# The fourth channel block of a depthwise convolution on GpSimd, and the first unit of the memory keys as split products

## The chip, the cores and the metric

One core of one Trainium2 chip runs the whole program in one launch. The metric is the device time of one execution in microseconds (us), as the median of several runs. Engines: PE is TensorE, DVE is VectorE, ACT is ScalarE, POOL is GpSimd and SP is SyncE, whose queue issues most DMAs.

## The reference, cut to what matters

Two transformer blocks on 256 tokens of width 1024, in float32. The change lies in the first block, in its mixer and in the projection of the memory keys that follows it:

```python
def conformer_conv(u, b_glu, w_dw, b_dw, ln_g, ln_b):
    u = u + b_glu
    a, gate = jnp.split(u, 2, axis=-1)
    z = a * jax.nn.sigmoid(gate)
    zp = jnp.pad(z, ((0, 0), (CONV_WIDTH - 1, 0), (0, 0)))
    z = lax.conv_general_dilated(zp, w_dw[:, None, :], ..., feature_group_count=D_CONV) + b_dw
    z = layernorm(z, ln_g, ln_b)
    return jax.nn.silu(z)

# memory_cross_attention
kv = mem_n @ w_mkv
k, v = jnp.split(kv, 2, axis=-1)
```

The convolution is causal and depthwise: 31 taps on 512 channels, each channel by itself. `mem_n` is 256 normalized memory rows of width 1024, and `w_mkv` is 1024 x 2048: its first 1024 columns give keys. After the mixer and the memory attention comes a mixture of 32 experts, then the second block.

## The kernel before, in words

Each engine has its own instruction stream, written out by hand, and semaphores order the streams against each other. The order of the Python calls in a stream is the order of its instructions; nothing is rearranged.

**Weights.** The weight matrices are cut into units of 1024 x 512, which SP loads in order into four ring slots (`load`, L3029). A slot is loaded again when PE has filled the last bank of the unit that was in it (`unit_last_fill`). The first units are, in order: `conv_g`, `conv_a`, `q`, `k`, `v`, `mem_kv0` to `mem_kv3`, `out0`, `out1` and so on; `mem_kv0` and `mem_kv1` give the memory keys, `mem_kv2` and `mem_kv3` the values.

**Two ways to multiply.** A plain unit goes through PE as float32 (`feature_major`, L610; its matmuls have the line L618). A split unit goes through as three products of reduced-precision halves (high x high, rest x high, high x rest; `split_feature_major`, L655, matmuls at L667; `token_steps`, L696, at L704). For a split unit ACT first casts the weights to their high part, half a unit at a time (`split_high`, L2519, L2543), and DVE subtracts it from the weights, which gives the rest (`split_rest`, L1633, L1638). The high part has one buffer for each half, shared by all units of the stage: ACT may cast half h of the next unit only when PE has used half h of this one. PE waits for `mixer_rest_ready` ahead of each half (L647). Units of the stage `mixer` (L411) are `q`, `k`, `v`, `mem_kv1`, `mem_kv2`, `mem_kv3`; `mem_kv0` is plain.

**The convolution.** The 512 channels lie as four blocks of 128 partitions x 256 tokens. When `conv_g` and `conv_a` have come out of PE, `gated_channels` (L1710) forms z and tap 0 (L1718) for two blocks at a time. `convolve` (L1720) then adds one tap of one block for each DVE instruction (L1724, 128 x 256, two SBUF inputs: the shifted z and the running sum). These calls stand between the subtractions of `split_rest` in DVE's stream, dealt out by hand (L1731 to L1769). 

**What follows.** DVE's stream goes on with the row maxima for the attention's softmax (`softmax`, L1612, L1622), and ACT's with the exponentials. PE's stream is: `q` and `k`, the transposes of the memory, `v`, `mem_kv0` (L939), `mem_kv1` (L940), the scores of the attention with the first half of `mem_kv2` between them, a wait for `conv_ready` and the channel sums of the convolution's layernorm (`channel_sums`, L952), the second half of `mem_kv2`, the transposes of the probabilities, and the rest of the block. The experts' weights are loaded by SP at marks that PE passes (`first_piece`, `first_half`, L3133 to L3158).

**POOL** issues five small DMAs at the start (L2998 to L3002) and then waits for an event in the experts' stage (L3004); it computes nothing.

Of the kernel before, what the change touches and what calls it, by code (L numbers as in the profile page):

```python
# [196 lines left out]
def two_blocks_kernel(nc, d, const_cols, out):  # L197
    ctx = ExitStack()
    with ctx:
# [28 lines left out]
        busiest = sb("busiest", [P, 1], I32)  # L228
        ps = ctx.enter_context(nc.psum_tensor("ps", [P, BANKS, 512], F32))
# [181 lines left out]
        split_stages = {"mixer": ["q", "k", "v"] + [f"mem_kv{c}" for c in range(1, 4)],  # L411
# [156 lines left out]
        with nc.Block() as block:  # L568

            @block.tensor  # L570
            def _(pe):
# [367 lines left out]
                feature_major("mem_kv0", "mem_k0", memT)  # L939
# [15 lines left out]
                pe.wait_ge(sem("conv_ready"), 1)  # L955
                channel_sums("conv_mean", conv)
# [603 lines left out]
            def _(dve):  # L1560
# [149 lines left out]
                def gated_channels(f):  # L1710
                    drained_by(dve, f"conv_g{f}")
                    bank = filled_by(dve, f"conv_a{f}")
                    for cb in (2 * f, 2 * f + 1):
                        ins = V.scalar_tensor_tensor(out=z[:, cb, TAPS - 1:ZW], in0=bank[:, (cb % 2) * T:(cb % 2) * T + T],
                                                     scalar=col("b_glu", cb), in1=glu[:, cb, :], op0=ALU.add, op1=ALU.mult)
                    drain(ins, f"conv_a{f}", wait=True)
                    for cb in (2 * f, 2 * f + 1):
                        step(V.tensor_scalar(conv[:, cb, :], z[:, cb, 0:T], tap(0, cb), col("b_dw", cb), ALU.mult, ALU.add), wait=False)  # L1718

                def convolve(taps, blocks=range(4)):  # L1720
                    for w in taps:
                        for cb in blocks:
                            dve.wait_ge(sem("dve_step"), counts["dve_step"] - len(blocks) + 1)
                            ins = V.scalar_tensor_tensor(out=conv[:, cb, :], in0=z[:, cb, w:w + T], scalar=tap(w, cb),  # L1724
                                                         in1=conv[:, cb, :], op0=ALU.mult, op1=ALU.add)
                            step(ins, "conv_ready" if w == TAPS - 1 and cb == 3 else "dve_step", wait=False)
# [25 lines left out]
                convolve(range(13, 15))  # L1752
# [28 lines left out]
                split_rest("mixer", 5, 0)  # L1781
# [19 lines left out]
                split_rest("mixer", 5, 1)  # L1801
# [159 lines left out]
                for t in range(TT):  # L1961
                    tops, one, two = stat(44 + 8 * t, 8), route_scratch(t)(96, EXPERTS), route_scratch(t)(128, EXPERTS)
                    step(V.tensor_tensor(two, chosen[:, t, :], one, ALU.subtract))
                    dve.wait_ge(sem("route_exp"), 2 * t + 2)
# [125 lines left out]
                dve.wait_ge(sem("lb_exp"), 2)  # L2090
# [16 lines left out]
                for c in range(2):  # L2107
                    for f in range(2):
                        at = (4 * c + 2 * f) * T
                        dve.wait_ge(sem("hq_sigmoid"), 2 * c + f + 1)  # L2110
                        step(V.scalar_tensor_tensor(out=hq[:, at:at + 512], in0=hq[:, at:at + 512], scalar=P ** -0.5, in1=hx[0][:, at:at + 512],
                                                    op0=ALU.mult, op1=ALU.mult), wait=False)
# [6 lines left out]
                dve.wait_ge(sem("hf_sigmoid"), 4)  # L2119
# [6 lines left out]
                dve.wait_ge(sem("log_forget"), 1)  # L2126
# [206 lines left out]
                for t in range(TT):  # L2333
                    live = cmp_p[:, t, :, 0:N_CMP]
                    dve.wait_ge(sem("cmp_exp_ready"), t + 1)
# [134 lines left out]
            def _(act):  # L2470
# [161 lines left out]
                split_high("mixer", 5, 0)  # L2632
                for blk in blocks1:
                    probs_turned(blk, range(0, HEADS * blk["nk"] // P // 4, 2))
                split_high("mixer", 5, 1)
# [86 lines left out]
                for t in range(TT):  # L2722
                    tops = stat(44 + 8 * t, 8)
                    act.wait_ge(sem("choice_shift_ready"), 2 * t + 2)
                    step(S.activation(stat(504, 4), logits[:, t, 0:4], ACT.Exp, bias=tops[:, 1:2], accum_out=tops[:, 5:6]), "route_exp")
                    step(S.activation(tops[:, 4:5], tops[:, 4:5], ACT.Exp), "route_exp")
# [55 lines left out]
                step(S.activation(e0, e0, ACT.Exp), "lb_exp", wait=False)  # L2782
                step(S.activation(e1, e1, ACT.Exp), "lb_exp")
# [4 lines left out]
                for c in range(2):  # L2788
                    split_high("proj", 3, c)
                    for f in range(2):  # L2790
                        at = (4 * c + 2 * f) * T
                        drained_by(act, f"hq{c}{f}")
                        step(S.activation(hx[0][:, at:at + 512], hq[:, at:at + 512], ACT.Sigmoid), "hq_sigmoid", wait=False)
                for c in range(2):
                    split_high("proj", 4, c)
                    for f in range(2):
                        at = (4 * c + 2 * f) * T
                        drained_by(act, f"hf{c}{f}")
                        step(S.activation(hb[:, at:at + 512], hb[:, at:at + 512], ACT.Sigmoid), "hf_sigmoid", wait=False)
# [24 lines left out]
                step(S.activation(hx[0], hb, ACT.Ln), "log_forget")  # L2824
# [55 lines left out]
                for t in range(TT):  # L2880
                    act.wait_ge(sem("cmp_shifted"), t + 1)
                    live = cmp_p[:, t, :, 0:N_CMP]
                    step(S.activation(live, live, ACT.Exp), "cmp_exp_ready", wait=False)
# [111 lines left out]
            def _(pool):  # L2995
                pool.wait_ge(sem("mem_landed"), 16)
                with nc.allow_non_contiguous_dma("small weights, read once"):
# [4 lines left out]
                    pool.dma_start(route_b[:, 4:36], d["b_route_expert"][0].rearrange("g e -> (g e)").partition_broadcast(P)).then_inc(sem("route_landed"), 16)  # L3002

# [216 lines left out]
```

## Time and profile before

| what | value |
| --- | --- |
| median of 3 runs | 1236.5 us (1236.13 to 1236.99) |
| the profiled execution, its own time | 1236.69 us |
| its span in the trace | 1234.9 us |
| PE busy | 1082.8 us (88%) |
| DVE busy | 615.0 us (50%) |
| ACT busy | 468.6 us (38%) |
| POOL busy | 9.2 us (1%), 19 instructions |

The span runs from the first to the last instruction on the core; 1.8 us of the execution's time lie around it. A busy share is a mean over stages that have different limits, so the table says only where to look; the stage of the change is read from its own windows and from the chain of waits. In a timeline a merged row has its first start, the time it covers, and the number of instructions (x); instructions of one engine overlap in part, so the spacing of starts is what one more of them costs.

### The profile page before, as it was taken

What the parts mean: (1) busy time and instruction counts of PE and PEld (TensorE: products, weight loads), DVE (VectorE), ACT (ScalarE), POOL (GpSimd) and SP (SyncE); (2) the same over time, 40 slices, a digit from 0 to 9 for tenths busy, and PEclk for the clock granted to TensorE, in tenths of its full rate; (3) what the DMA queues carried; (4) which work ended last, traced back from release to release, by engine and by line L of the source; (5) the groups of instructions that cost most, each with busy time, mean ns of one, the idle gap of its engine ahead of it and who ended that gap; (6) DMA issues with size and microseconds to landing.
All of it is one profiled execution on the core that took longest, in us unless ns stands there. A gap on an engine that the chain in (4) does not pass through costs nothing.

```text
span 1234.9 us, 17308 instructions
## 1 busy us (share of the span) xinstructions
PE 1082.8 (88%) x7415; PEld 783.4 (63%) x7415; DVE 615.0 (50%) x993; ACT 468.6 (38%) x716; POOL 9.2 (1%) x19
## 2 busy tenths in 40 slices
PE   9999999997675666575758999999999999999998
PEld 8987898733131122131315987878887688888886
DVE  6998756410000000000004698987578666775476
ACT  7436624310000000000004566646487634554353
POOL 0000000000000000000000100000000000000000
PEclk9999999999788788787879999999999999999999
DMA  9643494799999999999998454454544164455430
GB/s 379 222 168 112 191 375 191 299 424 436 429 430 431 430 431 429 427 434 425 437 420 360 162 176 167 154 163 162 205 157 185 39 237 178 163 195 204 171 137 35
DMA packets 23727, 332.49 MB, mean 269 GB/s; under 512 B 2768, under 2 KB 3168, under 8 KB 5088
## 3 DMA queue, kind: packets, MB, share of 16 engines
q1 hardware_dynamic: 22592, 328.16, 66.7%
q0 software_dynamic: 1056, 3.18, 0.8%
q8 instruction: 61, 1.00, 0.3%
q14 instruction: 18, 0.15, 0.0%
HBM read 330.28 MB, written 1.05 MB: 268 GB/s over the span
## 4 chain that ended last, share of the span: by engine, by line
PE 67%; DMA 18%; DVE 5%; ACT 5%; another core or an unknown queue 3%; issue 2%; DVEq 0%; SPq 0%; ACTq 0%
DMA homes<-in_w_up 14%; PE ps L704 11%; PE ps L767 9%; PE ps L1509 7%; PE ps L1130 7%; PE ps L667 7%; PE ps L686 4%; DMA homes<-in_w_down 4%; PE ps L1158 3%; PE ps L688 2%; PE ps L916 2%; PE ps L798 2%; PE ps L1101 2%; ACT arena L2510 1%
## 5 line engine op out<-in xcount | busy, mean ns | idle before, releaser
L1130 PE MATMUL ps<-homes,arena 128*32 128x512 f32 x1024 | 157.0, 773 | 91.0 <-DMA homes<-in_w_up 50.0
L1638 DVE TENSOR_TENSOR parts<-ring,parts 128x2048 fp32r<-128x2048 f32 x70 | 160.0, 2291 | 71.1 <-ACT parts L2543 70.5
L704 PE MATMUL ps<-parts 128*128 128x512 f32 x768 | 181.2, 393 | 2.3 <-DVE parts L1638 2.2
L2543 ACT CAST parts<-ring 128x2048 fp32r<-128x2048 f32 x70 | 133.2, 1906 | 122.4 <-PE ps L667 36.8
L2001 DVE TENSOR_TENSOR arena<-arena,ps 128x512 f32<-128x512 f32 x8 | 5.5, 688 | 335.5 <-PE ps L1130 335.5
L1130 PEld LDWEIGHTS ps<-homes,arena 128*32 128x32 f32 x1024 | 39.1, 136 | 206.5 <-issue 112.9
L704 PEld LDWEIGHTS ps<-parts 128*128 128x128 f32 x768 | 142.4, 188 | 34.5 <-issue 4.7
L767 PE MATMUL ps<-parts 128*128 128x512 f32 (+1 forms) x504 | 113.3, 382 | 0.3 <-DVE parts L1645 0.3
L767 PEld LDWEIGHTS ps<-parts 128*128 128x128 f32 x504 | 90.5, 188 | 20.6 <-issue 3.2
L1509 PE MATMUL ps<-parts 128*128 128x512 f32 x384 | 87.3, 389 | 0.0
L1158 PE MATMUL ps<-homes,arena 128*32 128x512 f32 x512 | 64.7, 648 | 22.8 <-DMA homes<-in_w_down 19.7
L667 PE MATMUL ps<-parts 128*128 128x256 f32 x672 | 82.1, 284 | 0.0
L1509 PEld LDWEIGHTS ps<-parts 128*128 128x128 f32 x384 | 72.0, 188 | 14.9
L667 PEld LDWEIGHTS ps<-parts 128*128 128x128 f32 x672 | 81.2, 192 | 0.1
L686 PE MATMUL ps<-x_parts,parts 128*128 128x512 f32 x224 | 79.3, 399 | 0.0
L2736 ACT COPY arena<-ps 128x512 f32<-128x512 f32 x8 | 4.7, 586 | 156.1 <-PE ps L1139 156.1
L688 PE MATMUL ps<-x_parts,parts 128*128 128x256 f32 x224 | 62.9, 281 | 0.0
L1158 PEld LDWEIGHTS ps<-homes,arena 128*32 128x32 f32 x512 | 18.9, 117 | 61.7 <-issue 56.8
L2734 ACT ACTIVATE arena<-ps 128x512 f32<-128x512 f32 x8 | 4.8, 598 | 133.8 <-PE ps L1130 133.8
L1645 DVE TENSOR_TENSOR parts<-ring,parts 128x2048 fp32r<-128x2048 f32 x22 | 50.0, 2288 | 10.2 <-ACT parts L2549 10.1
L686 PEld LDWEIGHTS ps<-x_parts,parts 128*128 128x128 f32 x224 | 42.1, 188 | 10.5
L1724 DVE SCALAR_TENSOR_TENSOR arena<-arena,cols 128x256 f32<-128x256 f32 x120 | 48.4, 479 | 0.0
(412 smaller groups left out, 1407.5 us busy)
## 6 DMA issues: line engine op xcount, KB each, us to landing
ring<-in_units SPq DMA_DIRECT2D x35, 2048.0 KB, 7.9
homes<-in_w_up SPq DMA_DIRECT2D x13, 4096.0 KB, 45.1
homes<-in_w_gate SPq DMA_DIRECT2D x11, 4096.0 KB, 43.1
ring<-in_units SPq DMA_DIRECT2D x37, 1024.0 KB, 5.3
homes<-in_w_down SPq DMA_DIRECT2D x9, 4096.0 KB, 44.8
homes<-in_w_down SPq DMA_DIRECT2D x6, 2048.0 KB, 29.2
homes<-in_w_gate SPq DMA_DIRECT2D x5, 2048.0 KB, 12.7
spare<-in_units SPq DMA_DIRECT2D x5, 2048.0 KB, 8.7
```

The costliest lines, as they stand in the source:

```text
L667: mm = nc.tensor.matmul(banks[f][:, half * T:half * T + T], w[:, k, at:at + P], v[:, 4 * h + k, :], start=h + half + k + n == 0, stop=h + ...
L686: nc.tensor.matmul(banks[j].rearrange("p (s q) -> p s q", s=2), w[:, k, cut], x_both[:, 4 * h + k, :, :], start=h + k == 0, stop=False)
L688: mm = nc.tensor.matmul(banks[j][:, 0:T], w_rest[:, k, cut], x_high[:, 4 * h + k, :], start=False, stop=h == 1 and k == 3)
L704: mm = nc.tensor.matmul(banks[t], v[:, 4 * h + k, t * P:t * P + P], w[:, k, :], start=h + k + n == 0, stop=h == 1 and k == 3 and n == 2)
L767: mm = nc.tensor.matmul(bank, a, b[:, j, cut], start=k + n == 0, stop=k == KT - 1 and n == 2)
L1130: mm = nc.tensor.matmul(ps[e * CAP:e * CAP + CAP, bank, :], picked[:, 2 * u + k, e * CAP:e * CAP + CAP], w(e, k), start=u + k == 0, stop=u ...
L1158: mm = nc.tensor.matmul(ps[e * CAP:e * CAP + CAP, down_banks[c], :], hiddenT[:, 2 * u + k, e * CAP:e * CAP + CAP], w(e, k), start=u + k == ...
L1509: mm = nc.tensor.matmul(tiles[t], v[:, 4 * h + k, t * P:t * P + P], w[:, k, :], start=k4 + h + k + n == 0, stop=k4 == 3 and h == 1 and k = ...
L1638: step(V.tensor_tensor(rest_half(name, h), split_half(name, h), w_high[stage][h].bitcast(F32), ALU.subtract), f"{stage}_rest_ready", wait= ...
L1645: step(V.tensor_tensor(rest_half(name, h), split_half(name, h), pair_high[stage][2 * c + h].bitcast(F32), ALU.subtract), "pair_rest_ready" ...
L1724: ins = V.scalar_tensor_tensor(out=conv[:, cb, :], in0=z[:, cb, w:w + T], scalar=tap(w, cb), in1=conv[:, cb, :], op0=ALU.mult, op1=ALU.add)
L2543: step(S.copy(w_high[stage][h], split_half(name, h)), f"{stage}_high_ready", wait=False)
```

## The change

It does four things.

1. The fourth block (cb 3) leaves DVE. POOL computes it: tap 0 with one instruction, then for each of the other 30 taps a product into a scratch tile and an addition to the running sum, each behind a semaphore of the one before. PE waits for `conv_block_ready` of all 31 ahead of the channel sums, after its wait for `conv_ready`.
2. `mem_kv0` becomes a split unit, the fourth of the stage `mixer`. ACT gets two more casts and DVE two more subtractions.
3. The taps of blocks 0 to 2 are dealt out anew. Block 2 runs ten taps behind blocks 0 and 1, so one call may have three, or at its end only one instruction for each n. ACT casts the two halves of `mem_kv1` and `mem_kv2` ahead of copying out the keys of the unit before.
4. Six semaphores of later stages are folded into others (for example `route_exp`, `lb_exp` and `cmp_exp_ready` into `exp_ready`), with the counts adjusted; the same instructions signal and wait.

The diff without the renamed semaphores:

```diff
+        side_term = sb("side_term", [P, 1, T])
...
-        split_stages = {"mixer": ["q", "k", "v"] + [f"mem_kv{c}" for c in range(1, 4)],
+        split_stages = {"mixer": ["q", "k", "v"] + [f"mem_kv{c}" for c in range(4)],
...
                 pe.wait_ge(sem("x_rest_ready"), 2)
-                feature_major("mem_kv0", "mem_k0", memT)
+                split_feature_major("mem_kv0", "mem_k0", mem_high, mem_rest)
...
                 pe.wait_ge(sem("conv_ready"), 1)
+                pe.wait_ge(sem("conv_block_ready"), TAPS)
                 channel_sums("conv_mean", conv)
...
+                        if cb < 3:
+                            step(V.tensor_scalar(conv[:, cb, :], z[:, cb, 0:T], tap(0, cb), col("b_dw", cb), ALU.mult, ALU.add), wait=False)
...
-                def convolve(taps, blocks=range(4)):
-                    for w in taps:
-                        for cb in blocks:
+                def convolve(taps):
+                    for n in taps:
+                        blocks = [(cb, w) for cb, w in ((0, n), (1, n), (2, n - 10)) if 0 < w < TAPS]
+                        for cb, w in blocks:
                             dve.wait_ge(sem("dve_step"), counts["dve_step"] - len(blocks) + 1)
...
-                convolve(range(1, 11), range(2))
+                convolve(range(1, 11))
                 gated_channels(1)
-                convolve(range(1, 4), range(2, 4))
+                convolve(range(11, 13))
                 split_rest("mixer", 1, 0)
-                convolve(range(4, 8), range(2, 4))
+                convolve(range(13, 16))
                 split_rest("mixer", 1, 1)
-                convolve(range(8, 11), range(2, 4))
+                convolve(range(16, 18))
                 split_rest("mixer", 2, 0)
-                convolve(range(11, 13))
+                convolve(range(18, 20))
                 turned("memT", memT, "mem_norm_g")
                 split_rest("mixer", 2, 1)
...
-                convolve(range(13, 15))
+                convolve(range(20, 22))
+                split_rest("mixer", 3, 0)
                 dve.wait_ge(sem("forget_log"), 1)
...
-                split_rest("mixer", 3, 0)
-                convolve(range(15, 17))
+                convolve(range(22, 24))
                 split_rest("mixer", 3, 1)
-                convolve(range(17, 27))
+                convolve(range(24, 27))
                 split_rest("mixer", 4, 0)
-                convolve(range(27, 30))
+                convolve(range(27, 29))
                 split_rest("mixer", 4, 1)
-                convolve(range(30, TAPS))
+                convolve(range(29, 34))
+                split_rest("mixer", 5, 0)
+                convolve(range(34, TAPS + 10))
+                split_rest("mixer", 5, 1)
                 softmax(blocks1[0])
...
                 act.wait_ge(sem("key_bias_ready"), 2)
-                memory_keys(0)
-                for h in range(2):
-                    split_high("mixer", 4, h)
-                memory_keys(1)
+                for c in range(2):
+                    for h in range(2):
+                        split_high("mixer", 4 + c, h)
+                    memory_keys(c)
...
+                block, side_conv = z[:, 3, :], conv[:, 3, :]
+                drained_by(pool, "conv_a1")
+                nc.gpsimd.tensor_scalar(side_conv, block[:, 0:T], tap(0, 3), col("b_dw", 3), ALU.mult, ALU.add).then_inc(sem("conv_block_ready"), 1)
+                for w in range(1, TAPS):
+                    pool.wait_ge(sem("conv_block_ready"), w)
+                    nc.gpsimd.tensor_scalar(side_term[:, 0, :], block[:, w:w + T], tap(w, 3), None, ALU.mult).then_inc(sem("conv_term_ready"), 1)
+                    pool.wait_ge(sem("conv_term_ready"), w)
+                    nc.gpsimd.tensor_tensor(side_conv, side_conv, side_term[:, 0, :], ALU.add).then_inc(sem("conv_block_ready"), 1)
```

## Rows read from the trace of the kernel before

**Rows 1.** The chain that ended last, 60 to 150 us: start, us, what.

```profile
63.28 9.75 PE ps L704 x42
73.03 13.81 PE ps L618 x64
86.84 11.51 PE ps L667 x96
98.35 0.42 PE ps L821 x4
...
112.34 1.73 PE ps L952 x8
```

**Rows 2.** The same chain, 215 to 310 us.

```profile
243.29 13.99 PE ps L1130 x128
257.29 0.01 issue
257.30 32.02 DMA homes<-in_w_up
```

**Rows 3.** Busy time by stage: window, its us, then each engine, PEclk, DMA share, GB/s.

```profile
core 0: us, PE busy (x) PEld busy (x) DVE busy (x) ACT busy (x) POOL busy (x), PEclk, DMA share, GB/s
41.00:73.00 32.00, 31.96 (x228) 28.53 (x227) 30.87 (x56) 19.14 (x20) 0.00 (x0) 1.00 0.40 146
73.00:98.00 25.00, 25.00 (x160) 23.34 (x159) 25.00 (x51) 5.49 (x5) 0.00 (x0) 1.00 0.47 168
```

**Rows 4.** The same view, two stretches around the last marks before the experts.

```profile
219.00:225.00 6.00, 6.00 (x33) 5.04 (x32) 1.52 (x4) 2.80 (x5) 0.00 (x0) 1.00 0.50 175
230.00:236.00 6.00, 5.86 (x39) 4.94 (x38) 2.00 (x7) 1.31 (x3) 0.00 (x0) 1.00 0.97 389
```

**Rows 5.** DVE's instruction groups, 40.6 to 106.7 us: xcount, busy us, mean ns, idle before.

```profile
L1724 DVE SCALAR_TENSOR_TENSOR arena<-arena,cols 128x256 f32<-128x256 f32 x100 | 40.3, 480 | 0.0
L1638 DVE TENSOR_TENSOR parts<-ring,parts 128x2048 fp32r<-128x2048 f32 x8 | 18.3, 2286 | 0.9 <-ACT parts L2543 0.9
```

**Rows 6.** DVE's timeline, 39 to 108 us: start, us, engine, line, operation.

```profile
40.66 0.74 DVE L1718 TENSOR_SCALAR arena<-arena,cols 128x256 f32<-128x256 f32 x2
41.32 2.46 DVE L1724 SCALAR_TENSOR_TENSOR arena<-arena,cols 128x256 f32<-128x256 f32 x6
...
64.23 0.28 DVE L1747 TENSOR_SCALAR arena<-arena 8x256 f32<-8x256 f32 x1
64.55 0.41 DVE L1748 TENSOR_TENSOR arena<-arena 8x256 f32<-8x256 f32 x1
...
65.31 2.29 DVE L1751 TENSOR_TENSOR parts<-arena,parts 128x2048 fp32r<-128x2048 f32 x1
...
70.69 0.41 DVE L1754 TENSOR_TENSOR arena<-arena 8x256 f32<-8x256 f32 x1
...
72.47 2.29 DVE L1638 TENSOR_TENSOR parts<-ring,parts 128x2048 fp32r<-128x2048 f32 x1
...
77.85 2.28 DVE L1638 TENSOR_TENSOR parts<-ring,parts 128x2048 fp32r<-128x2048 f32 x1
80.05 15.92 DVE L1724 SCALAR_TENSOR_TENSOR arena<-arena,cols 128x256 f32<-128x256 f32 x40
95.89 2.29 DVE L1638 TENSOR_TENSOR parts<-ring,parts 128x2048 fp32r<-128x2048 f32 x1
...
106.63 0.28 DVE L1622 CUSTOM_DVE_ANT_0 arena<-ps,consts 128x128 f32<-128x128 f32 x1
```

**Rows 7.** ACT's casts of weights in its timeline, 57 to 105 us; idle before in brackets.

```profile
67.84 1.91 ACT L2543 CAST parts<-ring 128x2048 fp32r<-128x2048 f32 x1
...
73.12 1.91 ACT L2543 CAST parts<-ring 128x2048 fp32r<-128x2048 f32 x1 [2.17 <-PE ps L704]
...
92.68 1.91 ACT L2543 CAST parts<-ring 128x2048 fp32r<-128x2048 f32 x1 [5.22 <-PE ps L667]
```

**Rows 8.** DVE's timeline after 80 us: its last wait for scores, and its slowest 128x256.

```profile
111.48 0.42 DVE L1622 CUSTOM_DVE_ANT_0 arena<-ps,consts 128x256 f32<-128x256 f32 x1 [1.37 <-PE ps L829]
...
132.91 1.75 DVE L1804 RECIPROCAL arena<-arena 128x256 f32<-128x256 f32 x1 [1.15 <-ACT arena L2643]
```

**Rows 9.** POOL's timeline: its first DMA issues, and the next one after them.

```profile
20.03 0.68 POOL L2998 DMA_DIRECT2D forget_w<-in_narrow  x1 [19.58 <-DMA arena<-in_mem]
20.70 0.52 POOL L2999 DMA_DIRECT2D forget_b<-in_b_forget  x1
...
636.39 0.54 POOL L3005 DMA_DIRECT2D arena<-in_final_g  x1 [613.56 <-PE ps L1130]
```

**Rows 10.** DVE's timeline, 12 to 24 us: what ran beside the first issues.

```profile
14.91 6.69 DVE L1699 TENSOR_TENSOR parts<-ring,parts 128x2048 fp32r<-128x2048 f32 x3
```

More of the change, by code:

```diff
@@ L1725, in convolve @@
                                                          in1=conv[:, cb, :], op0=ALU.mult, op1=ALU.add)
-                            step(ins, "conv_ready" if w == TAPS - 1 and cb == 3 else "dve_step", wait=False)
+                            step(ins, "conv_ready" if w == TAPS - 1 and cb == 2 else "dve_step", wait=False)
                 gated_channels(0)
@@ L1780, in _ @@
                     probs_turned(blk)
-                split_rest("mixer", 5, 0)
+                split_rest("mixer", 6, 0)
                 def attn1_weighed(blk):
@@ L1800, in _ @@
                 attn1_weighed(blocks1[1])
-                split_rest("mixer", 5, 1)
+                split_rest("mixer", 6, 1)
                 attn1_factor(1)
@@ L2117, in _ @@
                     split_rest("proj", 4, c)
[L2119 removed]
+                dve.wait_ge(sem("sigmoid_ready"), 8)
                 for h in range(HG_HEADS):
@@ L2724, in _ @@
                     act.wait_ge(sem("choice_shift_ready"), 2 * t + 2)
-                    step(S.activation(stat(504, 4), logits[:, t, 0:4], ACT.Exp, bias=tops[:, 1:2], accum_out=tops[:, 5:6]), "route_exp")
-                    step(S.activation(tops[:, 4:5], tops[:, 4:5], ACT.Exp), "route_exp")
+                    step(S.activation(stat(504, 4), logits[:, t, 0:4], ACT.Exp, bias=tops[:, 1:2], accum_out=tops[:, 5:6]), "exp_ready")
+                    step(S.activation(tops[:, 4:5], tops[:, 4:5], ACT.Exp), "exp_ready")
                 def expert_quad(tag, n):
@@ L2781, in _ @@
                 act.wait_ge(sem("lb_ready"), 1)
-                step(S.activation(e0, e0, ACT.Exp), "lb_exp", wait=False)
-                step(S.activation(e1, e1, ACT.Exp), "lb_exp")
+                step(S.activation(e0, e0, ACT.Exp), "exp_ready", wait=False)
+                step(S.activation(e1, e1, ACT.Exp), "exp_ready")
                 split_high("proj", 2, 1)
@@ L2792, in _ @@
                         drained_by(act, f"hq{c}{f}")
-                        step(S.activation(hx[0][:, at:at + 512], hq[:, at:at + 512], ACT.Sigmoid), "hq_sigmoid", wait=False)
+                        step(S.activation(hx[0][:, at:at + 512], hq[:, at:at + 512], ACT.Sigmoid), "sigmoid_ready", wait=False)
                 for c in range(2):
@@ L2798, in _ @@
                         drained_by(act, f"hf{c}{f}")
-                        step(S.activation(hb[:, at:at + 512], hb[:, at:at + 512], ACT.Sigmoid), "hf_sigmoid", wait=False)
+                        step(S.activation(hb[:, at:at + 512], hb[:, at:at + 512], ACT.Sigmoid), "sigmoid_ready", wait=False)
                 def projection(u):
@@ L2823, in _ @@
                 act.wait_ge(sem("forget2_ready"), HG_HEADS)
-                step(S.activation(hx[0], hb, ACT.Ln), "log_forget")
+                step(S.activation(hx[0], hb, ACT.Ln), "forget_log")
                 projection(4)
@@ L2882, in _ @@
                     live = cmp_p[:, t, :, 0:N_CMP]
-                    step(S.activation(live, live, ACT.Exp), "cmp_exp_ready", wait=False)
+                    step(S.activation(live, live, ACT.Exp), "exp_ready", wait=False)
                 filled_by(act, "cmpS1")
```

15 lines of the change are left out of this document (7 added, 8 removed).

## The prediction, made before the changed kernel was run

> **What bounds the kernel now.** I read the chain of waits first, because a small edit only counts where it lies on that chain. From the last transposes of the mixer to the experts the chain is PE nearly without a break: the values, 64 plain matmuls of mem_kv0 for 13.81 us, 96 split ones of mem_kv1 for 11.51 us, the scores, the channel sums at 112.34 us [rows 1]. So the reader should see PE as the engine that sets the end of this stage. The busy time by stage says what stands close behind it: from 41 to 73 us DVE is busy 30.87 of 32 us, from 73 to 98 us all 25, while ACT is busy 19.14 and 5.49 us and POOL not at all; the granted clock is 1.00, so the higher level of 2.4 GHz [rows 3]. DVE has no room, and what fills it is 100 taps at 480 ns each and eight subtractions of 2286 ns [rows 5]. Then the question is whether a gain here reaches the end. The experts' stage waits for weights from 257.30 us on [rows 2], and a DMA-bound stage can swallow an earlier start. But the transfers that fill it are released by marks that PE passes: the DMA share is 0.50 at 219 to 225 us and 0.97 only at 230 to 236 us [rows 4]. If PE comes sooner, the DMAs begin sooner by as much, and I pass the gain on one to one.
>
> **PE.** mem_kv0 turns from 64 plain matmuls into 96 split ones of the size of mem_kv1's. That is 13.81 less 11.51, so 2.30 us less on the chain [rows 1]. SP's one load behind it (out0, released when mem_kv0's last bank is filled) is released sooner by the same.
>
> **DVE.** A tap costs the spacing of starts: 40 between 80.05 and 95.89 us, 0.396 each; a subtraction costs 80.05 less 77.85, 2.20 us [rows 6]. Removed: 30 taps (11.9 us) and one tap 0 (0.33 us, half of the 0.66 between 40.66 and 41.32). Added: two subtractions (4.4 us), and a wait for the previous instruction in the ten calls that hold block 2 alone. Where DVE waits for itself, a 0.28 us instruction is followed 0.32 us later [rows 6], so 0.04 over its length; ten taps at 0.52 instead of 0.396 are 1.2 us. In all DVE has 6.6 us less to do. That buys nothing by itself, since DVE is not on the chain; it only pays for the new subtractions, if they come in time. I follow DVE from the subtraction at 65.31 us [rows 6], ahead of which it has 27 taps instead of 28 since the fourth block's input was ready:
> - First half of mem_kv0: 65.31 + 2.2 + 6 taps (2.4) = 69.9; ACT's cast ends at 67.84 + 1.91 = 69.75 [rows 7]; ready at 72.1, PE wants it at 73.03 [rows 1]. 0.9 us to spare.
> - Second half: the scan and its neighbours (1.78 us, 70.69 to 72.47), 6 taps, subtraction: 78.5. The cast ends at 75.0 [rows 7]; PE wants it after half the unit, 73.03 + 5.76 = 78.8. 0.3 us to spare.
> - mem_kv1: 9 taps and a subtraction, 84.3 against 84.54; then 6 taps and one, 88.9 against 90.3. 0.2 and 1.4 us to spare.
> - mem_kv2: 9 taps, three of them alone (3.9), subtraction: 95.0 against 96.1; 7 taps alone (3.6), subtraction: 100.8, wanted near 109.
> So PE is fed, but by tenths of a us. I take the cost as 0 and keep 0 to 0.5 us. After that DVE is early: it came to the softmax at 106.63 us [rows 6] and comes now at 100.8, before PE has the scores. At its end it already waited 1.37 us for them at 111.48 us [rows 8], so the softmax goes with PE.
>
> **ACT.** Two more casts, 3.8 us, at places where it idles (5.49 of 25 us busy [rows 3]); casting ahead of copying out the keys holds two banks a little longer, which PE wants again only with the second block's scores. Cost 0, covered by the 5.22 us that ACT waited ahead of its cast at 92.68 us [rows 7]. If that cover were gone, one cast (1.91 us) would go ahead of the exponentials. The semaphores that are folded change no instruction: 0.
>
> **POOL.** 61 instructions of 128 x 256, in a chain, from about 40.7 us (behind z's last write) to the channel sums, which PE would reach at 112.34 - 2.3 = 110.0 us [rows 1]. Its queue is empty there: the issues near 20 us are past and the next is at 636.39 us [rows 9]. No row shows POOL computing. From below I take DVE's 0.396 us for such a tap, 61 of which end at 65 us; from above the slowest instruction of this shape in the trace, the 1.75 us reciprocal [rows 8], which ends at 147.5 us. I take 0.8 us, twice DVE's tap and nearer to it because these are the same arithmetic, with a wait each: the end is at 89.5 us, 20 us early. POOL costs nothing as long as an instruction stays below 69.3 / 61 = 1.14 us. The Trainium skill has one price (GPSIMD Engine Reference, "Elementwise — side-by-side cycle accounting"): an addition of 2048 columns takes 4497 ns, so 0.56 us for 256 would be an estimate by that page; the sum would stay as it is.
>
> **What POOL does to DVE** is the one cost with both ends far apart. The nearest rows are the issues at 20.03 and 20.70 us, beside DVE's subtractions with two SBUF inputs: 0.68 and 0.52 us, against 0.54 with DVE idle at 636.39 us [rows 9], while the three subtractions took 6.69 us, 2.23 each, and are no longer than later ones of 2286 ns [rows 5, 10]. Neither felt the other. I take 0, the value of the only rows that show the two together, and nothing excludes a cost: an issue reads no tile. The other end is below, as a rival.
>
> **The sum.** The profiled execution took 1236.69 us, 1.8 us of it outside the span. 1236.69 - 2.30 = 1234.4, and as it is 0.2 us above the median of 1236.5, that becomes 1234.2. Its own range is 1233.6 to 1235.2 (0.5 us of late subtractions, and some tenths either way where a shifted start meets other transfers). 0.2% of 1236.5 is 2.5 us, about what a measurement can tell: the gain is just under it.
>
> **Rivals.**
> 1. *POOL and DVE take turns at one read port*: slower. A tap's elements stream in 2.20 / 8 = 0.275 us of its 0.396, so DVE has 0.12 us between two taps in which another engine costs it nothing. If POOL reads as fast as DVE and bars DVE's second input while it does, a product (one operand) costs DVE 0.275 - 0.12 = 0.16 us and an addition (two, through one port) 0.55 - 0.12 = 0.43 us: 31 x 0.16 + 30 x 0.43 = 17.9 us. If additions are no worse than products it is 9.8 us. POOL fits at most one instruction between two of DVE, and DVE has some 66 until the first half of mem_kv1, so about three quarters, 7 to 13 us, fall where only 0.2 to 0.9 us are to spare, and PE waits for the subtractions. It decides from 0.3 + 2.3 = 2.6 us on, 0.04 us for each of POOL's instructions. Time: 1234.2 + 13 = 1247, from 1241 to 1252. For it: every tap and subtraction has two SBUF inputs, and DVE has no idle time. Against it: rows 9 and 10, as far as they go. The Trainium skill speaks for this one (SBUF — State Buffer, "Who interferes with whom"): DVE with two SBUF inputs and a GpSimd instruction that reads SBUF exclude each other, the second waits until the first is finished. By that rule the time would be this rival's; no run here shows it yet.
> 2. *POOL is too slow*: at 1.75 us it ends at 147.5 us and PE stands at the channel sums for 37 us, 1272. It decides at 1.14 us. Against it: twice DVE's price leaves 20 us.
> 3. *The gain is given back*: POOL costs DVE a little, or the new halves come a little late, 1 to 4 us in all. Same time, 1234.8 to 1238.5. For it: margins of 0.2 and 0.3 us.
>
> **How the numbers follow.** The forecast has 0.42, rival 1 0.36, rival 2 0.08, rival 3 0.14. The forecast's own middle is 0.2 us short of the bound, so of its 0.42 I count 0.2 as faster and 0.22 as same. Rival 3 gives 0.12 to same and 0.02 to slower. Slower: 0.36 + 0.08 + 0.02 = 0.46. No single case beats the forecast, but slower as a whole is likelier than either of the others. The range runs from 1233.5 to 1252, which leaves out rival 2 and what lies beyond rival 1's end.
>
> **What would show it.** Right: the chain has 11.5 us for 96 matmuls of mem_kv0, no idle PE ahead of any half, taps still 0.40 us apart while POOL runs, POOL's last addition well ahead of 110 us, and the experts' first wait near 255 us. Wrong: taps spaced 0.5 us or more between 41 and 100 us and PE idle ahead of L667 until a subtraction (rival 1); PE idle ahead of L952 until POOL (rival 2). If PE is fed and the time still is not 2 us lower, passing the gain through the experts' transfers was the wrong step.

## The result, and the profile after

The changed kernel takes 1248.57 us (median of 6 runs, 1247.76 to 1249.08), the kernel before 1236.36 us in the same comparison. The ratio is 1.0095, with a 95% interval of 1.0084 to 1.0106: slower by 12.2 us (10.4 to 13.1), where 2.3 us faster was forecast. It is what rival 1 gave (1247, from 1241 to 1252). The profiled execution took 1247.76 us with a span of 1246.0 us.

The busy time of the whole span, from the page of the changed kernel:

```profile
PE 1081.6 (87%) x7447; PEld 786.1 (63%) x7447; DVE 626.9 (50%) x964; ACT 472.1 (38%) x718; POOL 83.2 (7%) x80
```

DVE was to have 6.6 us less to do and is busy 11.9 us longer than the 615.0 us of before. So its instructions have become longer. By stage (columns as in [rows 3]; the two last windows lie inside the first two):

```profile
41.00:73.00 32.00, 30.21 (x214) 27.25 (x213) 31.86 (x40) 17.45 (x19) 29.82 (x25) 0.95 0.42 152
73.00:98.00 25.00, 18.77 (x121) 17.41 (x121) 24.87 (x31) 8.84 (x8) 23.18 (x21) 0.91 0.36 120
55.00:65.00 10.00, 10.00 (x81) 9.25 (x80) 10.00 (x16) 3.34 (x5) 9.27 (x9) 0.83 0.20 44
80.00:88.00 8.00, 6.91 (x46) 6.70 (x45) 7.90 (x11) 0.98 (x1) 7.37 (x8) 0.80 0.45 191
```

Against [rows 3] PE has lost 6.2 of 25 us in the second window, DVE is nearly full in both, and POOL is nearly full as well. The granted clock, 1.00 before, is 0.80 to 0.95. PE's timeline names what it waits for; these are its waits from 50 us to the scores:

```profile
54.66 7.49 PE L668 MATMUL ps<-parts 128*128 128x256 f32 x48 [1.76 <-DVE parts L1640]
79.44 7.47 PE L668 MATMUL ps<-parts 128*128 128x256 f32 x48 [2.59 <-DVE parts L1640]
88.04 6.02 PE L668 MATMUL ps<-parts 128*128 128x256 f32 x48 [1.14 <-DVE parts L1640]
96.56 13.24 PE L668 MATMUL ps<-parts 128*128 128x256 f32 x96 [2.50 <-DVE parts L1640]
```

L668 is the split matmul (L667 before), L1640 the subtraction (L1638). The four are the second half of k, the two halves of mem_kv0 and the first of mem_kv1: each time PE stands until DVE has subtracted. The chain of waits says the same; it ran on PE in [rows 1], and now it lies on DVE until mem_kv1 (L1728 is a tap, L1724 before):

```profile
46.16 5.70 DVE arena L1728 x9
51.86 2.75 DVE parts L1640
...
87.99 5.69 DVE arena L1728 x9
93.67 2.75 DVE parts L1640
...
123.88 1.73 PE ps L953 x8
...
254.83 13.88 PE ps L1132 x128
```

Nine taps take 5.70 us, 0.633 each, where [rows 6] had 0.396, and these subtractions take 2.75 where one took 2.20 (others in this chain still take 2.20). The channel sums (L953) start at 123.88 us instead of 112.34 [rows 1], 11.54 us later. PE's own account of that: waits of 1.76 + 2.59 + 1.14 + 2.50 = 8.0 us; the four groups of matmuls take longer than in a fed unit (5.76 for 48, half of 11.51, and 11.51 for 96) by 1.73, 1.71, 0.26 and 1.73, 5.4 us; less the 2.30 us gained by the split unit. That is 11.1; 0.4 us are not assigned. Of the 5.4 us the lower clock is some 4.2: at a clock of 1.00, behind a wait, 48 matmuls take 6.02 us (the third row) and 96 take 12.01 (the run with filled waits below). The shift then goes through to the experts whole: their first matmuls (L1132) start at 254.83 us in the chain, 11.54 us after the 243.29 of [rows 2].

Now both engines side by side, POOL's timeline (L3016 is the product, L3018 the addition) and then DVE's over the same stretch:

```profile
44.22 2.54 POOL L3018 TENSOR_TENSOR arena<-arena,side_term 128x256 f32<-128x256 f32 x1
...
51.72 0.74 POOL L3018 TENSOR_TENSOR arena<-arena,side_term 128x256 f32<-128x256 f32 x1
52.56 2.84 POOL L3016 TENSOR_SCALAR side_term<-arena,cols 128x256 f32<-128x256 f32 x1
...
64.10 0.98 POOL L3016 TENSOR_SCALAR side_term<-arena,cols 128x256 f32<-128x256 f32 x1
65.16 0.74 POOL L3018 TENSOR_TENSOR arena<-arena,side_term 128x256 f32<-128x256 f32 x1
...
43.88 2.28 DVE L1640 TENSOR_TENSOR parts<-ring,parts 128x2048 fp32r<-128x2048 f32 x1
46.09 5.77 DVE L1728 SCALAR_TENSOR_TENSOR arena<-arena,cols 128x256 f32<-128x256 f32 x9
51.78 2.83 DVE L1640 TENSOR_TENSOR parts<-ring,parts 128x2048 fp32r<-128x2048 f32 x1
...
64.21 1.65 DVE L1611 TENSOR_SCALAR arena<-ps,cols 128x256 f32<-128x256 f32 x4
```

Read the starts and ends against each other. DVE's subtraction at 43.88 starts first; POOL's addition of 44.22, 0.74 us long elsewhere, ends at 46.76, about 0.6 us behind the subtraction's end at 46.16. At 51.72 POOL is first: the subtraction issued at 51.78 ends at 54.61, which is POOL's end (52.46) and the usual 2.2 us; and POOL's next product, issued at 52.56, ends at 55.40, 0.8 us behind DVE. At 64.21 they do not disturb each other: four DVE instructions that read PSUM and write SBUF (L1611) take 1.65 us, as before the change (L1609 there, 1.66 at 59.96 us), and POOL's product and addition beside them take their usual 0.98 and 0.74. So where a subtraction of DVE, with its two SBUF inputs, meets an instruction of POOL, the later one seems to stand until the earlier has finished. The experiments ask whether that is so, and whether it is the whole cost.

### The profile page after: what moved, and what is told of

The parts are those of the page before. It is cut to its first block, busy times and chain, and to the rows that moved or that the text cites. A ratio compares the mean times of both kernels' runs of the same rounds, so it can differ in the third digit from the quotient of the medians.

```text
span 1246.0 us, 17411 instructions
## 1 busy us (share of the span) xinstructions
PE 1081.6 (87%) x7447; PEld 786.1 (63%) x7447; DVE 626.9 (50%) x964; ACT 472.1 (38%) x718; POOL 83.2 (7%) x80
## 4 chain that ended last, share of the span: by engine, by line
PE 61%; DMA 18%; DVE 11%; ACT 5%; another core or an unknown queue 3%; issue 2%; SPq 0%; DVEq 0%; ACTq 0%
DMA homes<-in_w_up 11%; PE ps L705 10%; PE ps L768 9%; PE ps L1511 7%; DMA homes<-in_w_down 6%; PE ps L1132 6%; PE ps L668 5%; PE ps L687 4%; PE ps L1160 4%; DVE arena L1728 3%; DVE parts L1640 2%; PE ps L689 2%; PE ps L799 2%; PE ps L1103 2%
## 5 line engine op out<-in xcount | busy, mean ns | idle before, releaser
L1132 PE MATMUL ps<-homes,arena 128*32 128x512 f32 x1024 | 154.7, 765 | 89.3 <-DMA homes<-in_w_up 52.4
L1640 DVE TENSOR_TENSOR parts<-ring,parts 128x2048 fp32r<-128x2048 f32 x72 | 166.1, 2312 | 70.2 <-ACT parts L2550 69.6
L2550 ACT CAST parts<-ring 128x2048 fp32r<-128x2048 f32 x72 | 137.0, 1905 | 139.1 <-PE ps L668 52.8
L1132 PEld LDWEIGHTS ps<-homes,arena 128*32 128x32 f32 x1024 | 39.1, 135 | 202.4 <-issue 110.0
L705 PEld LDWEIGHTS ps<-parts 128*128 128x128 f32 x768 | 142.4, 188 | 34.9 <-issue 5.4
L668 PE MATMUL ps<-parts 128*128 128x256 f32 x768 | 98.7, 292 | 8.0 <-DVE parts L1640 8.0
L768 PEld LDWEIGHTS ps<-parts 128*128 128x128 f32 x504 | 90.4, 188 | 21.1 <-issue 3.0
L668 PEld LDWEIGHTS ps<-parts 128*128 128x128 f32 x768 | 97.2, 200 | 9.0 <-issue 5.7
L1160 PE MATMUL ps<-homes,arena 128*32 128x512 f32 x512 | 63.2, 634 | 23.2 <-DMA homes<-in_w_down 20.7
L1511 PEld LDWEIGHTS ps<-parts 128*128 128x128 f32 x384 | 72.0, 188 | 14.9
L1647 DVE TENSOR_TENSOR parts<-ring,parts 128x2048 fp32r<-128x2048 f32 x22 | 50.0, 2288 | 10.9 <-ACT parts L2556 10.8
L1728 DVE SCALAR_TENSOR_TENSOR arena<-arena,cols 128x256 f32<-128x256 f32 x90 | 52.5, 643 | 0.4
## 6 DMA issues: line engine op xcount, KB each, us to landing
homes<-in_w_gate SPq DMA_DIRECT2D x5, 2048.0 KB, 12.8
```

What stands on the lines that cost most here:

```text
L668: mm = nc.tensor.matmul(banks[f][:, half * T:half * T + T], w[:, k, at:at + P], v[:, 4 * h + k, :], start=h + half + k + n == 0, stop=h + ...
L705: mm = nc.tensor.matmul(banks[t], v[:, 4 * h + k, t * P:t * P + P], w[:, k, :], start=h + k + n == 0, stop=h == 1 and k == 3 and n == 2)
L768: mm = nc.tensor.matmul(bank, a, b[:, j, cut], start=k + n == 0, stop=k == KT - 1 and n == 2)
L1132: mm = nc.tensor.matmul(ps[e * CAP:e * CAP + CAP, bank, :], picked[:, 2 * u + k, e * CAP:e * CAP + CAP], w(e, k), start=u + k == 0, stop=u ...
L1160: mm = nc.tensor.matmul(ps[e * CAP:e * CAP + CAP, down_banks[c], :], hiddenT[:, 2 * u + k, e * CAP:e * CAP + CAP], w(e, k), start=u + k == ...
L1511: mm = nc.tensor.matmul(tiles[t], v[:, 4 * h + k, t * P:t * P + P], w[:, k, :], start=k4 + h + k + n == 0, stop=k4 == 3 and h == 1 and k = ...
```

## The experiments

The theory: POOL's reads of SBUF and DVE's second SBUF input exclude each other. The rivals: the waits that POOL's or DVE's semaphores bring, the new order of taps and the two subtractions more, or PE's lower clock.

### POOL silent: the block's 30 taps left out

```diff
-                pe.wait_ge(sem("conv_block_ready"), TAPS)
+                pe.wait_ge(sem("conv_block_ready"), 1)
...
-                for w in range(1, TAPS):
+                for w in range(1, 1):
```

> The changed kernel, but POOL computes tap 0 of the fourth block alone; the other 30 taps of that block are left out. PE waits for that one instruction. Theory A (POOL's reads of SBUF and DVE's second operand take turns): DVE's taps are 0.40 us apart again, PE waits for no half of mem_kv0 or mem_kv1, and the time is what was forecast for the change, 1234.3 us, 1233.5 to 1235.5. Theory B (the two new subtractions and the dealing of the taps make DVE late by themselves): taps 0.40 us apart, but PE still waits several us for halves, 1239 us or more.

Measured 1234.64 us against 1237.01, ratio 0.9981 (0.9967 to 0.9994): 2.4 us faster by the medians, 0.7 to 4.1 by the interval. The chain, and DVE's group of taps from 38 to 125 us (columns as in [rows 5]):

```profile
73.17 23.03 PE ps L668 x192
...
110.20 1.73 PE ps L953 x8
```

```profile
L1728 DVE SCALAR_TENSOR_TENSOR arena<-arena,cols 128x256 f32<-128x256 f32 x76 | 31.9, 479 | 0.4
```

The two units of keys run in one piece, 23.03 us for 192 matmuls, twice the 11.51 of [rows 1]; a tap lasts as long as before the change (479 ns, and 480 in [rows 5]). The channel sums come 2.1 us earlier than in [rows 1]. The new order of taps, the casts and the two subtractions more are thus as good as forecast: all of the loss comes with POOL's 60 instructions.

### POOL busy, but reading nothing

POOL keeps the number of its instructions and its semaphores, but 60 of the 61 only write; the taps of the block are left out again.

```diff
-                    nc.gpsimd.tensor_scalar(side_term[:, 0, :], block[:, w:w + T], tap(w, 3), None, ALU.mult).then_inc(sem("conv_term_ready"), 1)
+                    nc.gpsimd.memset(side_term[:, 0, :], 0.5).then_inc(sem("conv_term_ready"), 1)
...
-                    nc.gpsimd.tensor_tensor(side_conv, side_conv, side_term[:, 0, :], ALU.add).then_inc(sem("conv_block_ready"), 1)
+                    nc.gpsimd.memset(side_term[:, 0, :], 0.25).then_inc(sem("conv_block_ready"), 1)
```

> The changed kernel, in which POOL's 30 products and 30 additions are 60 memsets of a 128x256 scratch tile with the same waits, so the taps 1 to 30 of the fourth block are left out. POOL writes SBUF and reads nothing. Theory A in the form of the read port: taps 0.40 us apart, 1234.3 us, 1233.5 to 1235.5. Its rival (any tile access of POOL, writes too, stops DVE): taps 0.5 us apart or more, 1240 us or more.

Measured 1234.08 us, ratio 0.998 (0.9969 to 0.9991). The groups of POOL and DVE from 38 to 125 us:

```profile
L3018 POOL MEMSET side_term<- 128x256 f32 x30 | 9.5, 317 | 1.7
L3016 POOL MEMSET side_term<- 128x256 f32 x30 | 9.4, 312 | 1.7
...
L1728 DVE SCALAR_TENSOR_TENSOR arena<-arena,cols 128x256 f32<-128x256 f32 x77 | 32.3, 478 | 0.4
```

DVE does not feel them. It is neither the semaphores nor that POOL is awake, nor its writes. Memsets end sooner, though: POOL is busy here for 20 us only, so the next run has POOL read, at full length, beside DVE's old work.

### The chain beside the kernel before

The kernel before, with 31 products and 30 additions on a tile of POOL's own; nobody waits for them. (POOL also sets the tile once, and a few semaphores of a later stage are folded; neither is shown here.)

```diff
+                drained_by(pool, "conv_a1")
+                nc.gpsimd.tensor_scalar(side[:, :], side[:, :], tap(0, 3), col("b_dw", 3), ALU.mult, ALU.add).then_inc(sem("side_step"), 1)
+                for w in range(1, TAPS):
+                    pool.wait_ge(sem("side_step"), 2 * w)
+                    nc.gpsimd.tensor_scalar(side[:, :], side[:, :], tap(w, 3), None, ALU.mult).then_inc(sem("side_step"), 1)
+                    pool.wait_ge(sem("side_step"), 2 * w + 1)
+                    nc.gpsimd.tensor_tensor(side[:, :], side[:, :], side[:, :], ALU.add).then_inc(sem("side_step"), 1)
```

> The kernel before, whose POOL runs the same chain of 31 products and 30 additions of 128x256 on a scratch tile of its own, from the same event on; nobody waits for it. Theory A: taps 0.60 us apart while it runs, DVE ends its last tap some 12 to 18 us later than 106.7 us, PE then waits for the softmax: 1244 to 1252 us. Theory B: nothing changes for DVE, 1236.4 us within 0.5.

Measured 1254.42 us, ratio 1.0154 (1.0124 to 1.0183): 17.4 us slower, by work that no engine uses, and above the expected range. PE's two longest waits up to the scores, in its timeline:

```profile
54.34 6.02 PE L668 MATMUL ps<-parts 128*128 128x256 f32 x48 [1.11 <-DVE parts L1639]
113.91 1.62 PE L705 MATMUL ps<-parts 128*128 128x512 f32 x3 [12.85 <-DVE parts L1639]
```

DVE and POOL use nothing here that the other one writes, so the loss needs no dependence on POOL's result. DVE's taps last 606 ns in the mean (480 in [rows 5]), and most of the loss falls where the first half of the first unit of the values is subtracted, not at the softmax, as expected.

### The block on POOL, with mem_kv0 left plain

```diff
+                        if cb < 3:
+                            step(V.tensor_scalar(conv[:, cb, :], z[:, cb, 0:T], tap(0, cb), col("b_dw", cb), ALU.mult, ALU.add), wait=False)
...
-                def convolve(taps, blocks=range(4)):
+                def convolve(taps, blocks=range(3)):
```

POOL's chain is that of the change, counted by one semaphore in place of two, and a few semaphores of a later stage are folded as in the run before.

> The kernel before with the fourth block on POOL and nothing else: mem_kv0 stays plain and the taps of the other three blocks stay in their old places. Theory A: DVE is rid of 12 us of taps and pays about as much or more for POOL's reads; halves of k and v come late by 3 to 4 us as they do in the changed kernel, the plain mem_kv0 then lets DVE catch up, and POOL ends near 115 us: 1238 to 1244 us. Theory B: without the new subtractions DVE is only relieved, and PE is as before: 1236.4 us within 0.7.

Measured 1248.41 us, ratio 1.0086 (1.0057 to 1.0115), above the expected range. DVE is spared 31 instructions (some 12.2 us) and given nothing in their place, and still PE waits:

```profile
106.46 1.62 PE L705 MATMUL ps<-parts 128*128 128x512 f32 x3 [7.43 <-DVE parts L1640]
```

The place was wrong as well: no half of k or v comes late. Between the subtractions of mem_kv1 and the first of mem_kv2 stand 30 taps, which take 18.91 us in the chain, 0.63 each, and there PE waits. Rival 1's prices, 0.16 and 0.43 us for product and addition, may have been too low, and the lower clock (0.77 from 97 to 110 us) was left out. The next run measures the prices.

### Prices by themselves

A program by itself, run once, in phases: POOL alone, DVE alone, then both together: taps beside products, beside additions and beside memsets; taps whose running sum lies in PSUM; products with one input on DVE; and wide subtractions. The instructions have the shapes of the kernel and wait for their own engine's semaphore as there (cut here to the calls):

```python
V.scalar_tensor_tensor(out=o, in0=x[:, 0, i % 31:i % 31 + T], scalar=x[:, 1, i:i + 1], in1=o, op0=ALU.mult, op1=ALU.add)
V.tensor_scalar(scaled[:, i % 3, :], x[:, 0, 32:32 + T], x[:, 1, i:i + 1], None, ALU.mult)
V.tensor_tensor(wide_c[:, :], wide_a[:, :], wide_b[:, :], ALU.subtract)
G.tensor_scalar(term[:, :], x[:, 0, i:i + T], x[:, 1, i:i + 1], None, ALU.mult)
G.tensor_tensor(side[:, :], side[:, :], term[:, :], ALU.add)
```

> A kernel of its own that leaves the whole computation out and stores x: stretches in which DVE and POOL run known instructions of 128x256 (DVE also 128x2048), first each alone, then side by side. Theory A (POOL's reads and DVE's second SBUF operand take turns): taps with both tensors in SBUF go from 0.40 us apart to 0.5 to 0.7 beside POOL's products and beside its additions, stay at 0.40 beside POOL's memsets, and taps whose running sum lies in PSUM, so with one SBUF input, stay as they are alone, beside products and additions both. A wide subtraction (2.2 us) makes a POOL instruction wait up to its whole length. DVE's tensor_scalar with one input: unchanged (0.33 us) if only the second operand counts; slowed if it takes the same port for its one input. Rival (POOL slows any DVE instruction): all of DVE's forms slowed alike, PSUM too.

The timeline (L62 is a tap, into `sums` in SBUF or `ps` in PSUM; L67 DVE's product with one input; L72 the wide subtraction; L108, L112 and L116 POOL's product, addition and memset):

```profile
10.68 8.05 POOL L108 TENSOR_SCALAR term<-x 128x256 f32<-128x256 f32 x8
18.82 6.33 POOL L112 TENSOR_TENSOR side<-side,term 128x256 f32<-128x256 f32 x8
...
28.30 9.59 DVE L62 SCALAR_TENSOR_TENSOR sums<-x,sums 128x256 f32<-128x256 f32 x24 [18.09 <-POOL term L124]
...
47.21 6.38 DVE L67 TENSOR_SCALAR scaled<-x 128x256 f32<-128x256 f32 x24
...
60.96 15.13 DVE L62 SCALAR_TENSOR_TENSOR sums<-x,sums 128x256 f32<-128x256 f32 x30 [0.26 <-POOL term L124]
61.02 14.45 POOL L108 TENSOR_SCALAR term<-x 128x256 f32<-128x256 f32 x14
...
76.47 18.49 DVE L62 SCALAR_TENSOR_TENSOR sums<-x,sums 128x256 f32<-128x256 f32 x30 [0.26 <-POOL term L124]
76.52 12.22 POOL L112 TENSOR_TENSOR side<-side,term 128x256 f32<-128x256 f32 x14
...
95.34 11.96 DVE L62 SCALAR_TENSOR_TENSOR sums<-x,sums 128x256 f32<-128x256 f32 x30 [0.25 <-POOL term L124]
95.37 8.81 POOL L116 MEMSET term<- 128x256 f32 x24
...
122.11 11.85 DVE L62 SCALAR_TENSOR_TENSOR ps<-x,ps 128x256 f32<-128x256 f32 x30 [2.45 <-POOL term L124]
122.16 11.17 POOL L112 TENSOR_TENSOR side<-side,term 128x256 f32<-128x256 f32 x14
...
134.34 11.39 DVE L67 TENSOR_SCALAR scaled<-x 128x256 f32<-128x256 f32 x30 [0.25 <-POOL term L124]
...
149.84 12.23 DVE L72 TENSOR_TENSOR wide_c<-wide_a,wide_b 128x2048 f32<-128x2048 f32 x5 [3.99 <-POOL term L124]
149.91 22.12 POOL L108 TENSOR_SCALAR term<-x 128x256 f32<-128x256 f32 x14
```

Thirty taps beside memsets take 11.96 us, which is the 0.396 us each of taps alone (and of [rows 6]). Beside 14 products they take 15.13: (15.13 - 11.96) / 14 = 0.23 us for each product. Beside 14 additions 18.49: 0.47 us for each. A tap on POOL thus costs DVE 0.69 us (0.226 + 0.466), and a tap on DVE costs 0.40: handing the block over gives DVE more to bear (30 x 0.69 = 20.8 us) than it takes away (12.2). In the changed kernel DVE's busy time shows 18.5 us of it (11.9 more where 6.6 less was due). The same additions beside taps whose running sum lies in PSUM, so that DVE has one SBUF input, cost nothing (11.85 us). That is the test of the mechanism: same instructions, same columns, only the place of the running sum differs. DVE reads the running sum and writes it, so this test alone doesn't tell which of the two counts; the row of L1611 above does, where DVE writes SBUF out of PSUM and neither engine is slowed. The wide subtractions turn it round: 14 products take 22.12 us where they took 14.45 beside taps, while five subtractions take 12.23 where three alone took 6.95 (so 11.6 for five). POOL bears most of the price.

The Trainium skill says this in SBUF — State Buffer, "Who interferes with whom": two SBUF inputs on DVE and a reading GpSimd instruction shut each other out, and the later one waits until the earlier is through. The traces agree in each point: reads against reads (0.23 and 0.47 us), writes alone (no cost), one operand in PSUM (no cost), and the whole-instruction wait (2.83 us for a subtraction that takes 2.28).

### PE's waits filled, so that the clock stays

The changed kernel with idle products of PE ahead of the four late halves.

```diff
+                fill_waits = {("k", 1): 8, ("mem_kv0", 0): 12, ("mem_kv0", 1): 5, ("mem_kv1", 0): 12}
...
+                        if (name, h) in fill_waits:
+                            idle_products(fill_waits[name, h])
```

> The changed kernel, in which PE runs 5 to 12 idle bf16 products of 128x256 ahead of each of the four halves of k, mem_kv0 and mem_kv1 for which it waited 1.1 to 2.6 us. Nothing of the computation is changed. Theory A alone: DVE sets the pace, so the time stays at 1248.5 us within 1. Theory C (a part of the loss is that PE, having waited, gets a granted clock of 0.80 to 0.87 in the stretches behind): the clock is 1.0 in them, mem_kv1's 96 matmuls take 11.6 us instead of 13.2, and the time is 1.5 to 2 us lower, 1246.7.

Measured 1249.5 us, ratio 1.0095 (1.0079 to 1.0111), the ratio of the change itself. PE's timeline and two windows:

```profile
54.96 6.02 PE L672 MATMUL ps<-parts 128*128 128x256 f32 x48 [0.93 <-DVE parts L1644]
...
96.70 12.01 PE L672 MATMUL ps<-parts 128*128 128x256 f32 x96 [1.08 <-DVE parts L1644]
110.73 0.93 PE L709 MATMUL ps<-parts 128*128 128x512 f32 x3 [1.38 <-DVE parts L1644]
```

```profile
55.00:65.00 10.00, 10.00 (x86) 8.96 (x86) 10.00 (x15) 4.65 (x9) 9.27 (x9) 1.00 0.32 95
97.00:110.00 13.00, 12.35 (x104) 11.84 (x102) 12.89 (x17) 3.37 (x3) 12.09 (x11) 1.00 0.41 146
```

The clock is 1.00 where it was 0.83 and 0.87 (0.79 remains from 80 to 88 us). The second half of k takes 6.02 us instead of 7.49 and mem_kv1 12.01 instead of 13.24, 2.7 us less in all. But PE then stands 1.38 us at 110.73 for the next subtraction, and the channel sums start at 123.97 us in PE's timeline, where the changed kernel has 123.72. So in these two stretches the lower clock is no cause: it sits in time that PE would else have spent waiting for DVE. The interval alone would leave room for a gain of some 2 us; the timeline does not. The stretch from 80 to 88 us was not put right, so for it this is argued only: PE waits for DVE right behind it too, 1.14 us in the changed kernel.

### Four split units with all blocks on DVE

If POOL is the cause, the gain of the split unit should be there with POOL silent, if DVE can bear two subtractions (4.4 us) more. Here the block is back on DVE, the taps are dealt around the subtractions and the softmax, and PE takes the channel sums behind the turned probabilities.

```diff
-                        blocks = [(cb, w) for cb, w in ((0, n), (1, n), (2, n - 10)) if 0 < w < TAPS]
+                        blocks = [(cb, w) for cb, w in ((0, n), (1, n), (2, n - 10), (3, n - 10)) if 0 < w < TAPS]
...
-                pe.wait_ge(sem("conv_block_ready"), TAPS)
...
+                convolve(range(29, 30))
+                softmax(blocks1[1], lambda: convolve(range(30, 31)))
+                convolve(range(31, TAPS + 10))
```

> mem_kv0 split as in the change, but POOL computes nothing: all four blocks are on DVE, with no more taps ahead of each subtraction than it has room for, the rest around the softmax, and PE's first channel sums moved behind the transposes of the probabilities, where DVE has done the last taps. Theory A: DVE runs at 0.40 us for each tap, the halves are on time, PE gains the 2.3 us: 1234.5 us, 1233.5 to 1237 (DVE has 4.4 us more to do than before the change and may hold up the last part of the mixer by 1 to 2 us). Theory B (the halves are late by themselves): 1239 us or more.

Measured 1239.41 us, ratio 1.0015 (1.0006 to 1.0024): slower by 0.7 to 3.0 us, and above the expected range. Every half comes in time (both units of keys from 73.26 to 96.29 us), but three waits have moved behind the scores:

```profile
119.20 1.99 PE L952 MATMUL ps<-arena,consts 128*128 128x256 f32 x8 [0.84 <-DVE arena L1728]
127.12 1.99 PE L952 MATMUL ps<-arena,consts 128*128 128x256 f32 x8 [0.62 <-DVE arena L1806]
142.89 2.32 PE L767 MATMUL ps<-parts 128*128 128x512 f32 x9 [1.93 <-DVE parts L1830]
```

The last is a matter of order: two steps of the mixer's output weights, 4.39 us, stood ahead of the reciprocal that the output waits for. A second version mends it:

```diff
-                convolve(range(18, 19))
+                convolve(range(18, 20))
...
-                softmax(blocks1[1], lambda: convolve(range(30, 31)))
-                convolve(range(31, TAPS + 10))
+                softmax(blocks1[1], lambda: convolve(range(31, 33)))
+                convolve(range(33, TAPS + 10))
...
-                pair_rest("out", 0, 1)
...
+                pair_rest("out", 0, 1)
```

> The run before this one (all four blocks on DVE, four split units) had every half on time, but PE waited 0.84 us at 119.20 and 0.62 at 127.12 us for DVE and 1.93 us at 142.89 for the mixer's output, as two steps of the output stood ahead of the reciprocal in DVE's stream. Here four more taps stand ahead of the first half of mem_kv0, fewer behind the softmax, and one of the two steps of the output goes behind the subtractions. Nothing is left out. Theory A (with POOL silent, the waits left are only a matter of DVE's order): the three waits of 3.4 us shrink to under 1 us, halves still on time, the scores near 96.2 us, 1234.3 to 1236.5 us, so 0.3 to 2.3 us faster than the kernel before. Rival (DVE has 4.4 us of subtractions more than before and no place for them; what is moved forward makes a half late): PE waits 1 to 2 us for a subtraction of mem_kv0 or mem_kv1 or still at the output, 1238 us or more.

Measured 1235.78 us, ratio 0.999 (0.9977 to 1.0002). PE's only wait left between 70 and 145 us, and the chain at the experts:

```profile
142.34 3.01 PE L767 MATMUL ps<-parts 128*128 128x512 f32 x12 [0.23 <-DVE parts L1647]
```

```profile
241.58 13.99 PE ps L1130 x128
```

The experts start 1.71 us earlier than in [rows 2]. The median is 1.3 us lower, with an interval that reaches from 2.8 us faster to 0.2 us slower: against the changed kernel that is 12.8 us by the medians, against the kernel before a gain is likely but not shown.

## Why the prediction was wrong

- **PE: right.** 96 split matmuls replace 64 plain ones and the units take 23.03 us together when PE is fed. With POOL silent the time falls by 2.4 us (0.7 to 4.1), 2.3 were forecast.
- **DVE's order, ACT's casts: right.** With POOL silent PE waits for no half, margins of 0.2 and 0.3 us included, and by the instructions that follow them in DVE's timeline the halves of mem_kv0 are done at 72.10 and 78.46 us and those of mem_kv1 at 84.23 and 88.94; 72.1, 78.5, 84.3 and 88.9 were forecast.
- **The experts' stage: right.** Losses and gains pass one to one: 11.54 us of loss at the channel sums and at the experts' first matmul, and with POOL silent a gain of 2.14 us at the first and 2.11 at the second (241.18 us against 243.29).
The time it gave, 1247 us, is 1.6 us short of the median, which is in part luck: with the measured prices the same reckoning (three quarters of 21.2 us) gives some 16 us in place of 13, so 1250. The point from which it decides, 2.6 us, was passed several times over.
- **POOL's own price: a size off.** 0.8 us was taken, and 0.56 was the estimate beside it; beside taps alone a pair takes 0.98 + 0.74 us and two gaps, 1.9 us or 0.95 for each instruction, and with the wide subtractions between them the 61 took from 40.17 to 119.53 us, 1.30 each. That is above the 1.14 us of rival 2's condition. It decided nothing, because PE came to the channel sums at 123.88 us, later still; had PE been fed, POOL would have been late against 110 us (argued, no run has this). So the turns cost both engines, and that they also slow POOL was in no case of the prediction.
- **The clock** was not in it as a cost. It fell behind three of PE's waits, and where the run with filled waits kept it up, nothing was gained.
- **Rival 3's time** is a slip: 1 to 4 us on 1234.2 is 1235.2 to 1238.2 us, not 1234.8 to 1238.5. Nothing rests on it.

## What to carry to other kernels

An idle engine is not free capacity if it reads through what the full engine reads through: before moving work from DVE to POOL, price each POOL instruction on DVE (0.23 us a product, 0.47 us an addition of 128 x 256 here) and compare it with what is taken away (0.40 us a tap). A row where two engines run side by side is evidence on contention only if both use the disputed resource in it; otherwise it is no row at all, and the mechanism's chance must come from the operands. The moved work cost nothing here where POOL only writes (11.96 us for 30 taps) or where DVE's running sum lies in PSUM (11.85).

## What was not expected of the hardware

- On POOL a product with one SBUF input is dearer than an addition with two: 8.05 / 8 = 1.01 us against 6.33 / 8 = 0.79, start to start with a semaphore between. For DVE it is the addition that costs more (0.47 against 0.23).
- A DVE instruction with one SBUF input is slowed as well: multiplication by a column takes 6.38 / 24 = 0.27 us alone and 11.39 / 30 = 0.38 beside products. The same section of the Trainium skill has it (such an instruction can enter a two-port mode); I had looked only at the number of inputs. A short one is held just as long: in the changed kernel one of 128x8 (L1627) takes 0.74 us at 118.83, beside POOL's addition of 118.80, where it took 0.17 at 108.44 before (L1625 there).
- Behind PE's waits of 1.76, 2.59 and 2.50 us the granted clock has a mean of 0.78, 0.78 and 0.87 over the matmuls that follow, so in part the lower level (1.2 GHz) and in part 2.4 GHz; behind the wait of 1.14 us it is 1.00. There 48 matmuls take 6.02 us, behind the first two 7.5 us.
